# New sample states as one fp32 product per half in place of two rounded products

**Trace summary.** The page is one execution under the profiler, slowest core; times in us unless marked ns, Lnnn a source line. Parts: engine busy times, 40 slices in busy tenths (PEclk is TensorE's granted clock), DMA queues, the critical chain, the costliest instruction groups (busy, mean ns, idle before and its releaser), DMA issues.

```text
span 1659.6 us, 21003 instructions
## 1 busy us (share of the span) xinstructions
PE 1535.9 (93%) x8079; PEld 849.8 (51%) x8080; DVE 566.2 (34%) x1285; ACT 327.1 (20%) x589; POOL 183.5 (11%) x295
## 2 busy tenths in 40 slices
PE   5999999999979999999989999998899898999986
PEld 3677766767779984433434434343244343333432
DVE  1362656665564431512213122221122122212213
ACT  2232434344353312301001000100010001001002
POOL 3001232323347000000000000000000000000000
PEclk9996998989989999999999999998899999999998
DMA  7440343434344434999999999999799999999994
GB/s 244 131 132 20 111 131 105 131 105 138 119 125 141 146 124 171 385 427 428 429 429 428 427 428 429 429 429 427 294 429 428 429 429 428 429 427 429 429 428 187
DMA packets 122921, 495.25 MB, mean 298 GB/s; under 512 B 6882, under 2 KB 94990, under 8 KB 97438
## 3 DMA queue, kind: packets, MB, share of 16 engines
q1 hardware_dynamic: 85216, 471.74, 69.9%
q10 hardware_dynamic: 35888, 18.88, 3.9%
q0 software_dynamic: 1760, 3.87, 0.8%
HBM read 483.13 MB, written 11.34 MB: 298 GB/s over the span
## 4 chain that ended last, share of the span: by engine, by line
PE 66%; DMA 26%; DVE 4%; ACT 2%; issue 1%; SPq 1%; DVEq 0%; ACTq 0%
DMA ring_b<-in_w_gu 25%; PE bank L1251 16%; PE bank L808 15%; PE bank L1304 9%; PE bank L1090 8%; PE bank L793 3%; PE bank L1204 3%; PE bank L1105 2%; PE bank L1016 2%; PE bank L889 1%; PE bank L886 1%; PE bank L1360 1%; PE bank L1005 1%; PE bank L976 1%; PE bank L1240 1%
## 5 line engine op out<-in xcount | busy, mean ns | idle before, releaser
L1251 PE MATMUL bank<-ring_b,xe 128*64 128x512 f32 x1280 | 352.0, 615 | 42.7 <-DMA ring_b<-in_w_gu 42.7
L808 PE MATMUL bank<-arena,ring 128*128 128x320 f32 (+1 forms) x912 | 286.2, 465 | 0.5 <-ACT arena L1436 0.5
L1251 PEld LDWEIGHTS bank<-ring_b,xe 128*64 128x64 f32 x1280 | 116.0, 141 | 263.2 <-issue 262.8
L1251 PE MATMUL bank<-ring,xe 128*64 128x512 f32 x768 | 226.0, 594 | 5.4 <-DMA ring<-in_w_gu 5.1
L1304 PE MATMUL bank<-ring,actT 128*64 128x512 f32 x768 | 227.1, 595 | 0.5 <-issue 0.5
L808 PEld LDWEIGHTS bank<-arena,ring 128*128 128x128 f32 (+1 forms) x912 | 176.2, 201 | 73.2 <-issue 19.2
L1090 PE MATMUL bank<-rounded,rounded 128*128 128x320 f32 x640 | 142.9, 312 | 10.1 <-DVE ring_r L2106 10.1
L2236 DVE TENSOR_SCALAR swi<-bank 128x256 f32<-128x256 f32 x64 | 27.2, 425 | 338.2 <-PE bank L1251 333.1
L1424 ACT ACTIVATE swi<-swi 128x256 f32<-128x256 f32 x66 | 27.4, 417 | 567.3 <-DVE swi L2236 567.3
L1304 PE MATMUL bank<-ring_b,actT 128*64 128x512 f32 x256 | 112.9, 594 | 4.3 <-ACT actT L1764 4.3
L1251 PEld LDWEIGHTS bank<-ring,xe 128*64 128x64 f32 x768 | 75.0, 137 | 76.8 <-issue 76.8
(11 more groups left out here) (346 smaller groups left out, 1771.4 us busy)
## 6 DMA issues: line engine op xcount, KB each, us to landing
ring_b<-in_w_gu SPq DMA_DIRECT2D x83, 2048.0 KB, 17.1
ring<-in_w_down SPq DMA_DIRECT2D x50, 2048.0 KB, 18.8
ring<-in_w_gu SPq DMA_DIRECT2D x49, 2048.0 KB, 16.8
ring<-in_w_in SPq DMA_DIRECT2D x32, 1024.0 KB, 5.3
ring_b<-in_w_down SPq DMA_DIRECT2D x16, 2048.0 KB, 14.5
arena<-in_state_ssm ACTq DMA_DIRECT2D x16, 512.0 KB, 4.8
out<-arena ACTq DMA_DIRECT2D x16, 512.0 KB, 3.7
ring<-in_w_branch_ssd SPq DMA_DIRECT2D x8, 1024.0 KB, 5.4
```

Source lines behind the costliest of these rows:

```text
L808: mm = pe.matmul(bank[q % 2][0:cols, 0:T], w, hnT[:, k, :], start=(k == 0), stop=(k == KD - 1))
L1251: mm = pe.matmul(bank[q][side(h), :], xe[:, j, side(h)], moe_slot(2 * i + h)[:, 2 * FF * k + 512 * q:2 * FF * k + 512 * q + 512], start=Fa ...
```

**Timings so far.**

| | before |
|---|---|
| median of 3 runs | 1657.9 us (1652.85 to 1662.59) |
| profiled execution, its own time | 1661.39 us |
| its span in the profile | 1659.6 us |
| TensorE busy | 1535.9 us (93%) |
| VectorE busy | 566.2 us (34%) |
| ScalarE busy | 327.1 us (20%) |
| GpSimd busy | 183.5 us (11%) |
| mean granted TensorE clock | 0.957 |
| chain that ended last | PE 66%, DMA 26%, DVE 4%, ACT 2% |

**Computes.**

```python
xdt = (x.astype(f32) * dt[..., None]).reshape(bsz, nc, q, G, R, P)
decay_end = jnp.exp(a_cum[:, :, -1:, :] - a_cum).reshape(bsz, nc, q, G, R)
chunk_states = jnp.einsum('bclgn,bclgrp->bcgrpn', bc, xdt * decay_end[..., None])
def carry_step(s, inp):
    st, dec = inp
    return s * dec[..., None, None] + st, s
```

**Patch.** The split of B and of the weighted x for the samples is gone. Each half is now one plain fp32 product on 32 rows: four batches of 8 tokens are rows 0 to 31, the other four rows 32 to 63, so that B need only be masked to 4 copies, with a small mask `samehalf`. A dummy `after(2048)` keeps the places of what follows in memory. GpSimd's mask also waits for counts that its own earlier work has raised.

```diff
-        b_hi = after_r(N)
-        b_lo = after_r(N)[0:NS]
-        bmask_hi = after_r(DB, N)
-        bmask_lo = after_r(DB, N)[0:NS]
-        xs = after_r(2, P)
+        bmask = after(4, N)[0:NS]
+        after(2048)
...
+        samehalf = after(4)
...
-            link(pool.tensor_copy(samebatch[NS:2 * NS], samebatch[0:NS]))
+            for i in range(2):
+                link(pool.tensor_copy(samehalf[32 * i:32 * i + 32, 0:4], samebatch[32 * i:32 * i + 32, 4 * i:4 * i + 4]))
...
                 if g:
                     pool.wait_ge(S["sn_psum"], 8 * g)
-                pool.tensor_tensor(bmask_hi, b_hi.bitcast(F32).unsqueeze(1).to_broadcast([P, DB, N]),
-                                   samebatch[:].unsqueeze(2).to_broadcast([P, DB, N]), ALU.mult)
-                link(pool.tensor_tensor(b_lo, btok[0:NS, 2, :], b_hi[0:NS].bitcast(F32), ALU.subtract))
-                pool.tensor_tensor(bmask_lo, b_lo.bitcast(F32).unsqueeze(1).to_broadcast([NS, DB, N]),
-                                   samebatch[0:NS].unsqueeze(2).to_broadcast([NS, DB, N]), ALU.mult
+                if g + 1 < G:
+                    pool.wait_ge(S["pre_copied"], CG * (g + 1) + 1)
+                else:
+                    pool.wait_ge(S["sq_ready"], 4 * g - 1)
+                pool.tensor_tensor(bmask, btok[0:NS, 2, :].unsqueeze(1).to_broadcast([NS, 4, N]),
+                                   samehalf[0:NS].unsqueeze(2).to_broadcast([NS, 4, N]), ALU.mult
                                    ).then_inc(S["bm_ready"], 1)
+                pool.wait_ge(S["bm_ready"], g + 1)
...
             def new_state(j, half):
-                p, s4 = j % 2, slice(4 * half, 4 * half + 4)
+                p = j % 2
+                t = slice(32 * half, 32 * half + 32)
                 if half == 0:
                     pe.wait_ge(S["bm_ready"], j // 4 + 1)
-                    pe.wait_ge(S["xs_ready"], j + 1)
                     pe.wait_ge(S["sT_ready"], 2 * j + 2)
                 else:
                     pe.wait_ge(S["sn_ready"], 2 * j + 1)
-                pe.matmul(bank[7][:, :], xs[:, p, :], bmask_hi[:, s4, :], start=True, stop=False)
-                pe.matmul(bank[7][:, :], xs[0:NS, p, :], bmask_lo[:, s4, :], start=False, stop=True
+                pe.matmul(bank[7][:, :], xw[t, p, 2 * P:3 * P], bmask[t], start=True, stop=True
                           ).then_inc(S["sn_psum"], 1)
...
                 if g:
+                    act.wait_ge(S["sf_psum"], 4 * g)
                     act.wait_ge(S["bm_ready"], g)
-                    act.wait_ge(S["sf_psum"], 4 * g)
                 act.copy(btok[:, 0:2, :], bank[6][:, 0:2 * P].rearrange("p (c n) -> p c n", c=2))
-                for i in range(2):
-                    act.copy(b_hi[i * NS:i * NS + NS, :], bank[6][0:NS, 2 * P:3 * P])
                 act.copy(btok[0:NS, 2, :], bank[6][0:NS, 2 * P:3 * P]).then_inc(S["bt_ready"], 1)
...
                 by_head(xf[:, p, :], 3, 0, 1, P).then_inc(S["xw_ready"], 1)
-                dve.wait_ge(S["xw_ready"], j + 1)
-                link(dve.tensor_copy(xs[0:NS, p, :], xw[0:NS, p, 2 * P:3 * P]))
-                dve.tensor_tensor(xs[NS:2 * NS, p, :], xw[0:NS, p, 2 * P:3 * P], xs[0:NS, p, :].bitcast(F32),
-                                  ALU.subtract).then_inc(S["xs_ready"], 1)
```

More of the change, by code:

```diff
@@ L361, in build @@
                  "raw_ready", "pre_copied", "conv_done", "packed", "conv_act", "cs_psum", "cs_ready",
-                 "cb_psum", "cb_ready", "bt_psum", "bt_ready", "bm_ready", "xt_psum", "xw_ready", "xs_ready",
+                 "cb_psum", "cb_ready", "bt_psum", "bt_ready", "bm_ready", "xt_psum", "xw_ready",
                  "head_psum", "seg_ready", "exp_ready", "decay_ready", "e_ready", "ident_ready", "mlp_ready",
```

**Predicted.** TensorE was taken to bound the kernel where the change acts (297.01 of 300 us). One or two us back from side work and 0 to +3 us for 32 products summed to about -1 us: 1657 us, range 1649 to 1665.

**Effect.** The edit cost 0.82% of the run time.

| | before | after |
|---|---|---|
| median (runs) | 1659.34 us (6) | 1672.07 us (6) |
| range | 1652.85 to 1662.59 | 1668.83 to 1677.26 |
| ratio to before | | 1.0082, 95% interval 1.0058 to 1.0106 |
| profiled execution's span | 1659.6 us | 1670.5 us |

The kernel became 12.7 us slower by the medians, 0.8%. The head of the page after shows that the other engines did get lighter: VectorE from 566.2 to 550.5 us, GpSimd from 183.5 to 170.5 us, while TensorE rose from 1535.9 us.

A forecast was written before the change was run, and what follows sets the result against it.

The forecast's parts named there:

- the side work: DVE's splitting, ScalarE's rounding copies, GpSimd's wider masks: off engines that wait for TensorE, worth at most 3 us, one or two expected.
- 0.87 us together: Price of the old pair of rounded products (128 and 64 rows), from its start to the next instruction's start.
- Fewer rows shorten nothing: Claim that a product on fewer rows takes no less time; the 32 products change by between 0 and +3 us.
- 0.86 us for the plain product: Price of the new plain fp32 product of 512 columns: two instructions of 0.43 us, scaled from 320-column ones.
- the 64-row half already cost what the 128-row half did: Reading of the old pair: starts 0.44 us apart, next instruction 0.43 us after the second product's start.
- The rival that was named, the clock: In the stage, five or six more stretches at 0.83 cost 17 to 20 us, near 1675 us; slower by over 0.5%: 0.12.

**Why the prediction was wrong.**

The forecast was no change, 1657 us with 1649 to 1665; the measured median is 1672.07 us against 1659.34 us, a ratio of 1.0082 (1.0058 to 1.0106).

**The main cause.** TensorE bounds the SSD stage, and a plain product on 32 rows takes 1.05 us of the chain that ended last, where the pair of rounded products took 0.65 us. With the pair put back alone, and all the rest of the change kept, the kernel took 1657.51 us, level with before (ratio 1.0006, 0.9977 to 1.0036). Of the 32 pairs before, eight had TensorE waiting just ahead of them and took 0.83 to 0.93 us already; for those the plain product (1.05 to 1.12 us) adds only some 0.17 us. That makes 24 x 0.40 + 8 x 0.17 = 11.0 us. The medians differ by 12.7 us, with an interval of 9.6 to 17.6 us, so the sum lies within it; that 32 x 0.40 = 12.8 us comes closer is chance. In the two profiled executions, whose spans differ by 10.9 us, the stage ended 9.05 us later, somewhat less than 11.0 us. The difference is about what the clock gave back, which in these two executions cost 21.2 us before and 19.4 us after (the sum of 20 us times what the mean granted clock lacked to 1.00, over the fifteen stretches from 160 to 460 us).

**Right, as far as the runs tell: the side work is worth next to nothing.** The prediction said that the splitting and masking on VectorE, ScalarE and GpSimd lie off the path, with at most 3 us of TensorE's idle time to regain, and expected one or two back. VectorE's busy time fell by 15.7 us and GpSimd's by 13.0 us, the waits ahead of the product went from 2.7 to 2.4 us, and with the old pair and the new side work the kernel took 1657.51 us, where the kernel before took 1656.55 us on the same chip. Whether the one or two us came back lies within the noise.

**Wrong: "0.87 us together" for the pair.** This was the failed step, in two halves. The pair was priced at the distance of starts in one place, and in that place TensorE had waited: its first product there shows 0.50 us in the timeline and not the usual 0.63. Where TensorE doesn't wait, the first product's weight load hides behind the projection, and the pair adds 0.23 + 0.42 = 0.65 us to the chain in 24 of 32 cases. A rounded product of 512 columns thus streams in 0.23 us, not in 0.43 us. The records of the branch products said so too: 672 of them, of 320 columns, take 98.80 us of the chain, 0.147 us each, which is 0.235 us at 512 columns.

**Wrong: "Fewer rows shorten nothing", and so 0.86 us for the plain product.** The 0.86 us, scaled from the plain products on 128 rows, is exactly what a plain product takes on 128 rows: with the rest of the rows filled with zeros it took 0.86 us. But fewer rows lengthen it. On 32 rows and on 64 rows it took 1.05 us. The 0.19 us between them is as long as a weight load (183 ns on 32 rows, 190 ns on 128), and it comes once whenever the products go from 128 rows to a part of them: with two rounded products on 32 rows the first took 0.42 us, the second 0.23 us. Before, the pair paid it in its second product, 0.42 us on 64 rows, and this row was read as "the 64-row half already cost what the 128-row half did". On the way back to 128 rows something of the kind is paid again, with either form: the three transposes behind take 0.48 us instead of 0.33 us.

That the gap is a weight load that did not run ahead is seen in the loads' own records. Where TensorE had not waited, the load of a product on 32 or on 64 rows behind products on 128 rows started 0.07 us before the product ahead ended (27 of 32 places with either number of rows); the load of the plain product on 128 rows started 0.43 us before that end (26 of 32), and that of the second rounded product on the same 32 rows 0.39 us before it. The ends are modelled, but in the same way in all of them. What holds the load back at a change of rows no record tells.

The Trainium skill, "TensorE: Matmul & The Clock Gate", section "LDWEIGHTS (loading the stationary operand)", says that a weight load's time goes by its columns and not by its rows. The traces agree: 183 ns on 32 rows, 184 on 64 and 190 on 128. The same page of the Trainium skill, section "The mechanism", says that a load overlaps a running product only where the groups of rows differ, though it also lets a load into a background weight buffer run ahead. The measurements here decide against the "only": from 128 rows to 128 rows the load overlaps and nothing stands open (0.86 us for two instructions of 512 columns, as eight of 320 in 2.16 us give), and a change of the rows is what opens it.

**The two errors, summed.** With 0.65 us for the pair and 0.86 us for the plain product the sum would have been +6.7 us, at the upper edge of the range; the open load of 0.19 us per product makes the other 6.1 us. Both sums take all 32 places as places without a wait.

**The rival that was named, the clock, did not act between before and after.** It was to fall in five or six more stretches of 20 us; the mean granted clock was under 1.00 in ten of fifteen before and in nine of fifteen after. But rows and clock do hang together in this stage, as the last section tells.

**What to carry to other kernels.**

Price a product by what it adds to the chain in a place where TensorE did not wait, and look for the same type, columns and rows: here the sum was off by 0.22 us on one side and 0.19 us on the other, 32 times. Between products on all 128 rows, a lone product on 32 or 64 rows was no saving but a cost, and filling the rest of the rows with zeros took the kernel from 1.0082 to 0.9925 of the time before (1672.07 and 1643.64 us). Where one engine bounds a stage, lighter work on the other three, and even two instructions merged into what the program writes as one, are worth nothing unless that engine's own time falls.

**What the runs showed of the hardware that was not expected.**

Zeros in unused rows bought time twice. With the plain product on 128 rows the stage's chain reached the first rounding at 443.55 us, against 471.03 us with 32 rows:

```profile
443.55 2.33 ACT rounded L1682
```

11.7 us of these 27.5 are shorter products (0.86 us instead of 1.05, and the instructions behind them), and 0.7 us arose ahead of the first of these products. Most of the rest is the granted clock, which falls from 2.4 to 1.2 GHz for part of a round; each time the first projection tile behind the sixteen 8-column products shows it, with 3.6 to 4.6 us in the chain instead of 2.3. In the kernel before, with the fall, these were the two rows:

```profile
246.51 1.69 PE bank L1016 x16
248.20 3.84 PE bank L808 x8
```

With the plain product on 128 rows:

```profile
279.17 1.69 PE bank L1018 x16
280.86 2.25 PE bank L811 x8
```

Of thirteen stretches of 20 us (160 to 420 us), the mean granted clock was below 1.00 in nine before, in eight with the pair put back, in nine with two rounded products on 32 rows, in seven with the change, in six with the plain product on 64 rows, in four with two rounded products on 128 rows, and in none with the plain product on 128 rows. By 20 us times the missing share, that is 19.4 us lost before, 14.2 us with the change, 7.2 us with the rounded pair on 128 rows and none with the plain product on 128 rows, where the clock fell only in the next stretch (0.91 from 420 to 440 us). Each count is of one profiled execution, but the mean granted clock of the whole kernel bears it out in every execution: 0.966 to 0.971 with the plain product on 128 rows and 0.963 to 0.964 with the rounded pair there, against 0.955 to 0.960 with the change and 0.955 to 0.961 with the plain product on 64 rows; the kernel before ranged from 0.954 to 0.965, which takes in the rounded pair's. Whether the clock is held by the rows themselves, by the zeros in them, or by the gaps that go with a change of rows, was not told apart.
